# A hybrid decoder layer on eight cores: the decode tile is finished before the last prompt tile, and VectorE reads the HGRN heads out of PSUM

**Profile.** The page is one execution under the profiler, slowest core; times in us unless marked ns, Lnnn a source line. Parts: engine busy times, 40 slices in busy tenths (PEclk is TensorE's granted clock), DMA queues, the critical chain, the costliest instruction groups (busy, mean ns, idle before and its releaser), DMA issues.

```text
span 957.5 us, 20202 instructions; the slowest of 8 cores (948.0 to 957.5 us)
## 1 busy us (share of the span) xinstructions
PE 896.4 (94%) x5992; PEld 477.5 (50%) x5992; DVE 624.6 (65%) x1088; ACT 505.3 (53%) x1137; POOL 374.8 (39%) x726
## 2 busy tenths in 40 slices
PE   3987999999999999999898999999999999999996
PEld 3544555656565656544343444444444444444443
DVE  1945676767676767648766238886288872788822
ACT  4236766666667777565664126663066641566510
POOL 5005555555444444464332114443044430344400
PEclk9998999999999999998987899999999999999999
DMA  9996353333343333599989331001220011300012
GB/s 181 168 191 155 94 136 95 94 104 105 104 105 104 105 104 104 123 165 189 169 146 197 100 114 69 7 7 45 88 94 7 7 51 67 116 7 3 6 44 110
DMA packets 33048, 92.83 MB, mean 97 GB/s; under 512 B 3504, under 2 KB 9904, under 8 KB 32944
## 3 DMA queue, kind: packets, MB, share of 16 engines
q1 hardware_dynamic: 25632, 63.77, 21.3%
q0 software_dynamic: 7312, 27.79, 18.7%
HBM read 88.68 MB, written 30.65 MB: 125 GB/s over the span
## 4 chain that ended last, share of the span: by engine, by line
PE 49%; ACT 16%; issue 11%; DVE 10%; DMA 7%; POOL 6%; ACTq 1%; POOLq 0%; DVEq 0%; SPq 0%
PE ps L1174 17%; PE ps L1199 11%; PE ps L858 9%; PE ps L1032 6%; DVE cc L1866 4%; DMA RA_win<-w_in 4%; DVE cc L1869 4%; ACT cc L1523 3%; ACT og L1348 2%; PE ps L850 2%; DMA Sin<-ss 2%; ACT og L1346 1%; ACT ccS L1542 1%; ACT ff L1278 1%; ACT qkT L1333 1%
## 5 line engine op out<-in xcount | busy, mean ns | idle before, releaser
L1199 PE MATMUL ps<-h2T,RA_wfi 128*128 128x512 bf16 x1280 | 297.5, 388 | 10.9 <-DVE cc L1869 10.7
L1199 PEld LDWEIGHTS ps<-h2T,RA_wfi 128*128 128x128 bf16 x1280 | 123.7, 99 | 163.9 <-issue 43.4
L858 PE MATMUL ps<-RA_win,hT 128*128 128x512 bf16 x816 | 188.2, 381 | 2.7 <-DMA RA_win<-w_in 2.7
L1174 PE MATMUL ps<-Wfo,actT 128*128 128x512 bf16 x704 | 154.8, 383 | 0.0
L1866 DVE SCALAR_TENSOR_TENSOR cc<-ps,convw,cc 128x511 f32<-128x511 f32 x176 | 131.2, 745 | 35.8 <-ACT carry L1528 34.4
L1523 ACT ACTIVATE cc<-ps,convw 128x512 f32<-128x512 f32 x176 | 133.0, 779 | 23.6 <-PE ps L1199 22.8
L1869 DVE SCALAR_TENSOR_TENSOR cc<-ps,convw,cc 128x510 f32<-128x510 f32 x176 | 131.7, 749 | 18.7 <-DVE cc L1866 0.5
L804 POOL TENSOR_TENSOR actT<-cc,sgl 128x512 bf16<-128x512 f32 x88 | 103.3, 1174 | 74.5 <-DVE cc L1869 61.6
L858 PEld LDWEIGHTS ps<-RA_win,hT 128*128 128x128 bf16 x816 | 77.4, 98 | 86.2 <-issue 5.7
L1493 ACT ACTIVATE sgl<-cc 128x512 bf16<-128x512 f32 x88 | 55.4, 630 | 117.9 <-POOL cc L785 102.1
L1174 PEld LDWEIGHTS ps<-Wfo,actT 128*128 128x128 bf16 x704 | 69.3, 99 | 84.2 <-issue 7.1
(11 more groups left out here) (179 smaller groups left out, 1342.6 us busy)
## 6 DMA issues: line engine op xcount, KB each, us to landing
X<-x SPq DMA_DIRECT2D x18, 512.0 KB, 4.9
x1s<-X SPq DMA_DIRECT2D x17, 512.0 KB, 3.0
X<-x1s SPq DMA_DIRECT2D x17, 512.0 KB, 3.3
y<-X SPq DMA_DIRECT2D x17, 512.0 KB, 2.6
RA_win<-w_in POOLq DMA_DIRECT2D x8, 1024.0 KB, 26.7
Sin<-ss SPq DMA_DIRECT2D x16, 512.0 KB, 5.8
nss<-Sin SPq DMA_DIRECT2D x16, 512.0 KB, 4.8
RA_wfi<-w_fi POOLq DMA_DIRECT2D x8, 1024.0 KB, 22.9
```

The costliest lines, as they stand in the source:

```text
L858: ins = e.matmul(bank(bk), lhsT=hT[i % 3][:, k, :], rhs=Win[:, m, k, :], start=k == 0, stop=k == 7)
L1174: return e.matmul(bank(dbank(nd)), lhsT=lhs, rhs=Wfo[:, c, hf * 512:(hf + 1) * 512], start=c == 0, stop=c == 21)
L1199: ins = e.matmul(bank(f % 4), lhsT=w, rhs=h2T[:, :, k, :], start=k == 0, stop=k == 7)
```

**Starting point.**

| | us |
|---|---|
| time, median of 3 (lowest to highest) | 958.63 (958.07 to 958.79) |
| profiled execution, its own time | 959.12 |
| its span on the slowest core (of 948.0 to 957.5) | 957.5 |
| TensorE matmul (PE) busy | 896.4 (94%) |
| VectorE (DVE) busy | 624.6 (65%) |
| ScalarE (ACT) busy | 505.3 (53%) |
| GpSimd (POOL) busy | 374.8 (39%) |
| steps of the loop, 300 to 380 us: PE, DVE, ACT busy | 77.00, 57.05, 58.75 of 80 |

**Reference program.**

```python
h = rmsnorm(x); qa, fa, ia, ga, qb, kb, vb, gb = split(h @ w_in)         # 1024 -> 4096
f = lb + (1 - lb) * sigmoid(fa)
S_a[t] = diag(f[t]) S_a[t-1] + (1 - f[t]) ia[t]^T;  oa[t] = S_a[t]^T qa[t]     # HGRN2, 4 heads
S_b[t] = gamma S_b[t-1] + rope(kb)[t] vb[t]^T;      ob[t] = S_b[t]^T rope(qb)[t]  # retention, 4 heads
o = concat(rmsnorm_per_head(oa) * silu(ga), groupnorm_per_head(ob) * silu(gb))
x = x + o @ w_out                                                        # 1024 -> 1024
up = rmsnorm(x) @ w_ffn_in                                               # 1024 -> 2 x 2816
u, g = split(causal_depthwise_conv3(up)); x = x + (silu(g) * u) @ w_ffn_out
y = rmsnorm(x)            # returned with the new recurrent and convolution states
```

**Modification.**

- The HGRN heads' normalized readout is no longer written by ScalarE (`onx`) and then gated by VectorE; `ogx` on VectorE reads PSUM (the sample: `oS`), scales and gates in one instruction a head. The retention heads stay on ScalarE.
- `ogT` gets a semaphore count for each half, and the output projection waits for the second half only at its fifth matmul.
- In the loop the projection of `gb` and its silu come before those of `ga`.
- The sample's tile is finished before prompt tile 15: `nth` gives the new order, the sample has a third `mv` buffer, its transposed readout and projection use banks S0 and S1, and the pieces of the tail move to other chunks.
- At the start the load of `w_out` is issued after the last `w_in` block has landed, and `x` and state loads of SyncE leave one or two blocks earlier.
- The last `w_ffn_in` load becomes two, each with its own semaphore.
- The last tile's final norm squares, scales and stores in halves of 512 columns.

```diff
+    def nth(k):
+        return {15: 17, 16: 16}.get(k, k + 1)
...
+    def mvof(k):
+        return mv[2] if k == 16 else mv[k % 2]
     def ogbank(k):
-        return O1
+        return S0 if k == 16 else O1
+    def ybank(k):
+        return S0 if k == 16 else O0
@@ SyncE, start
-            e.wait_ge(l_win[GA], 16)
+            e.wait_ge(l_win[VB], 16)
             load_x(3)
             load_sin(0)
+            e.wait_ge(l_win[GA], 16)
+            load_sin(1)
             e.wait_ge(l_win[GB], 16)
-            load_sin(1)
             load_sin(2)
@@ GpSimd, start: the two loads of Wout move behind
             rp(0)
+            e.wait_ge(l_win[GB], 16)
+            for hf in range(2):
+                e.dma_start(out=Wout[:, hf]...)
@@ TensorE, output projection
-                    e.wait_ge(a_ogT, k + 1)
+                    e.wait_ge(a_ogT, 2 * nth(k) - 1)
...
                 for j in range(8):
-                    ins = e.matmul(bank(O0 + hf), ...)
+                    if hf == 0 and j == 4:
+                        e.wait_ge(a_ogT, 2 * nth(k))
+                    ins = e.matmul(bank(ybank(k) + hf), ...)
@@ TensorE, loop
+                Pgb(i)
                 Pga(i)
-                Pgb(i)
@@ TensorE, tail (before: Pog(14) at 1, Py(14) and Pu(15) at 2, Po(15) at 4, T2(14) at 6, Pog(15) at 8,
@@   Py(15) at 9, Pog(16) at 11, Py(16) at 12, T2(15) at 13, T2(16) at 16)
+   2: Pog(14), Pu(15)   3: Py(14)   5: Po(15)   6: Pog(16)   7: Py(16)   9: T2(14)
+   10: Pog(15)   11: Py(15)   13: T2(16)   16: T2(15)
@@ ScalarE: readout
                 for h in heads_:
-                    if h < 4:
-                        ins = e.activation(out=og[:, h, :], in_=src, func=AF.Identity, scale=m[:, 48 + h:49 + h])
-                    else:
+                    if h >= 4:
                         ins = e.activation(out=og[:, h, :], in_=src, func=AF.Identity, scale=..., bias=...)
...
-                e.activation(out=ogT[:, 0:4, :], in_=src[:, 0:4], func=AF.Identity, scale=nwa)
+                e.activation(out=ogT[:, 0:4, :], in_=src[:, 0:4], func=AF.Identity, scale=nwa).then_inc(a_ogT, 1)
                 e.activation(out=ogT[:, 4:8, :], in_=src[:, 4:8], func=AF.Identity, scale=nwb).then_inc(a_ogT, 1)
@@ ScalarE, loop
+                gbx(i)
                 gax(i)
-                gbx(i)
@@ VectorE: gate
             def ogx(k):
...
-                e.tensor_tensor(out=og[:], in0=og[:], in1=sg[gset(pos(k))][:], op=ALU.mult).then_inc(d_og, 1)
+                for h in range(4):
+                    src = quarter(O0, h) if k < 16 else oS[:, h, :]
+                    e.scalar_tensor_tensor(out=og[:, h, :], in0=src, scalar=mvof(k)[:, 48 + h:49 + h],
+                                           in1=sg[gset(pos(k))][:, h, :], op0=ALU.mult, op1=ALU.mult)
+                e.tensor_tensor(out=og[:, 4:8], in0=og[:, 4:8], in1=sg[gset(pos(k))][:, 4:8], op=ALU.mult
+                                ).then_inc(d_og, 1)
@@ VectorE, last tile's norm
-            yx(r)
+            xs = X[XS2[r % 3]]
+            e.wait_ge(p_yrs, r + 1)
+            for hf in range(2):
+                xh = xs[:, hf * 512:(hf + 1) * 512]
+                e.scalar_tensor_tensor(out=xh, in0=xh, scalar=st[:, 15:16], in1=wnf[...], ...).then_inc(d_y, 1)
```

More of the change, by code:

```diff
@@ L97, in build_program @@
     ES = mem.alloc("ES", [128, 4, 16], F32)
-    mv = [mem.alloc("mv", [128, 64], F32) for _ in range(2)]
+    mv = [mem.alloc("mv", [128, 64], F32) for _ in range(3)]
     pw = mem.alloc("pw", [128, 32], F32)
@@ L355, in build_program @@
         l_wout, l_wnf = [sem("l_wout%d" % i) for i in range(2)], sem("l_wnf")
-        l_wfi = [sem("l_wfi%d" % i) for i in range(10)]
+        l_wfi = [sem("l_wfi%d" % i) for i in range(11)]
         l_wfo = [sem("l_wfo%d" % i) for i in range(5)]
@@ L423, in store_x1 @@
             def store_x1(k):
-                e.wait_ge(d_x1, k + 1)
+                e.wait_ge(d_x1, nth(k))
                 e.dma_start(out=x1_d[k], in_=X[xslot(k)][:]).then_inc(o_x1[xslot(k)], 16)
@@ L429, in store_h2 @@
                 if 4 <= k < 16:
-                    e.wait_ge(d_h2, k + 1)
+                    e.wait_ge(d_h2, nth(k))
                     e.dma_start(out=h2_d[k], in_=h2st[:].rearrange("p k t -> p (k t)")).then_inc(o_h2, 16)
@@ L477, in sync @@
                 store_sin(u)
-            store_h2(14)
             e.wait_ge(d_S, 16)
@@ L481, in sync @@
                 e.dma_start(out=nhp_d[h] if h < 4 else nrp_d[h - 4], in_=S[:, h, :]).then_inc(o_s, 16)
+            store_x1(16)
+            store_h2(14)
             store_x1(15)
             store_h2(15)
-            store_x1(16)
             e.wait_ge(o_s, 16 * 8)
@@ L497, in store_sc @@
                             ).then_inc(o_sc[q % 2], 16)
-            e.wait_ge(a_xn2, 17)
+            e.wait_ge(a_xn2, nth(16))
             e.wait_ge(o_x1[1], 16 * 5)
@@ L506, in load_r @@
                     k = 13 + r
-                    e.wait_ge(a_xn2, k + 1)
+                    e.wait_ge(a_xn2, nth(k))
                     e.wait_ge(o_x1[XS2[r]], 16 * n_x1[XS2[r]])
@@ L534, in sync @@
                     e.wait_ge(d_y, r + 1)
-                    e.dma_start(out=y_d[n * 128:(n + 1) * 128, :], in_=X[XS2[r % 3]][:]).then_inc(o_y[r % 3], 16)
+                    if r < NT - 1:
+                        e.dma_start(out=y_d[n * 128:(n + 1) * 128, :], in_=X[XS2[r % 3]][:]).then_inc(o_y[r % 3], 16)
+                    else:
+                        e.dma_start(out=y_d[n * 128:(n + 1) * 128, 0:512], in_=X[XS2[r % 3]][:, 0:512]).then_inc(o_y[r % 3], 16)
+                        e.wait_ge(d_y, r + 2)
+                        e.dma_start(out=y_d[n * 128:(n + 1) * 128, 512:1024], in_=X[XS2[r % 3]][:, 512:1024]
+                                    ).then_inc(o_y[r % 3], 16)
                     if r + 3 < NT:
@@ L543, in sync @@
             for i in range(3):
-                e.wait_ge(o_y[i], 16 * ((NT - i + 2) // 3))
+                e.wait_ge(o_y[i], 16 * ((NT - i + 2) // 3 + (1 if i == (NT - 1) % 3 else 0)))
             e.wait_ge(o_nc, 16)
@@ L605, in rs2 @@
             def rs2(k_):
-                e.wait_ge(a_sq2, k_ + 1)
+                e.wait_ge(a_sq2, nth(k_))
                 k = own.mark(e.tensor_scalar(out=st[:, 5:6], in0=st[:, 4:5], scalar1=1.0 / 1024, scalar2=EPS, op0=ALU.mult,
@@ L621, in mvp @@
             def mvp(k):
-                m = mv[k % 2]
+                m = mvof(k)
                 te = tab[:, 16:24] if k == 16 else tab[:, 8:16]
@@ L626, in mvp @@
                 sm, df, vr, nh, s2 = pw[:, 0:8], pw[:, 8:16], pw[:, 16:24], pw[:, 24:28], pw[:, 28:32]
-                e.wait_ge(d_mv, k + 1)
-                if k >= 2:
+                e.wait_ge(d_mv, nth(k))
+                if 2 <= k < 16:
                     e.wait_ge(a_on, k - 1)
@@ L664, in pool @@
             rp(0)
+            e.wait_ge(l_win[GB], 16)
+            for hf in range(2):
+                e.dma_start(out=Wout[:, hf].rearrange("p k n -> p (k n)"), in_=w_out_d[:, hf * 4096:(hf + 1) * 4096],
+                            max_dma_last_dim=8192).then_inc(l_wout[hf], 16)
             rp(2)
@@ L700, in tail @@
             def tail(c):
-                if c == 3:
+                if c == -1:
+                    mvp(16)
+                elif c == 5:
                     rs2(14)
-                elif c == 4:
-                    mvp(15)
+                elif c == 6:
                     e.wait_ge(t_o, 16)
@@ L710, in tail @@
                     load_wfo(1, 9, 13)
-                elif c == 5:
-                    mvp(16)
+                elif c == 7:
+                    mvp(15)
                 elif c == 10:
-                    rs2(15)
+                    rs2(16)
                     e.wait_ge(d_og, 17)
@@ L718, in tail @@
                     e.wait_ge(t_y, 34)
-                    e.dma_start(out=Wfi[:, 16:20].rearrange("p c k a f -> p c (k a f)"), in_=w_fi_d[:, 18:22],
-                                max_dma_last_dim=8192).then_inc(l_wfi[9], 16)
+                    load_wfi(8)
+                    load_wfi(9)
                     load_wfo(3, 13, 19)
                 elif c == 13:
-                    rs2(16)
-                elif c == 16:
+                    rs2(15)
+                elif c == 17:
                     e.wait_ge(t_xn2, 17)
@@ L813, in pool @@
                 for n in DOWN[s]:
-                    yrs(r)
+                    if r < NT - 1:
+                        yrs(r)
+                    else:
+                        e.wait_ge(a_ysq, r + 1)
+                        k = own.mark(e.tensor_scalar(out=st[:, 13:14], in0=st[:, 8:9], scalar1=1.0 / 1024, scalar2=EPS,
+                                                     op0=ALU.mult, op1=ALU.add))
+                        e.wait_ge(own_p, k)
+                        e.wait_ge(a_ysq, r + 2)
+                        k = own.mark(e.tensor_scalar(out=st[:, 14:15], in0=st[:, 12:13], scalar1=1.0 / 1024,
```

(150 more changed lines are left out.)

16 lines of the change are left out of this document (6 added, 10 removed).

**After the run.** The kernel now needs 0.9% less time.

The change made the kernel faster: 949.64 us (median of 8, 948.95 to 951.18) against 958.35 us before (median of 8, 957.21 to 960.23), a ratio of 0.991 with a 95% interval of 0.990 to 0.9921. The profiled execution of after took 949.09 us, its span on the slowest core is 947.5 us (942.4 to 947.5). Further down, a few executions took 2 to 12% longer, with one half of the chip at a lower granted clock (two of ten with the order alone, one of four with the readout on ScalarE again, two of 26 of the kernel before): the ratios leave these out, the medians do not.

A forecast was written before the change was run, and what follows sets the result against it. The prediction took TensorE to bound the kernel, busy 896.4 of 957.5 us, with only its gaps to win: 6 us in the loop, 3 start, 2.5 seam, 0.5 end, 12 in sum, giving 946.6, told as 947 us (939 to 954).

The forecast's parts named there:

- the loop: Steady mixer loop, 110 to 405 us: TensorE's waits for ogT (5.4 us) and gate sg (2.0 us); 6 of 7.4 us won.
- the start: Start of the kernel: the sample's reads wait 8.3 us for the cast of loaded states; 3 us of it won.
- the seam: Passage into the FFN: TensorE waits 3.1 us for the last gated readout, 4.6 us for the convolution; 2.5 us won.
- the end: Last norm: square (1.06 us) runs half ahead, half the 1.28 us scaling leaves early; 0.8 us at most, 0.5 taken.
- VectorE has room: Steady loop: VectorE, busy 57 of 80 us, can take over the readout pieces that ScalarE loses.
- an estimate of 0.6 us: Steady loop: VectorE's estimated extra time per tile for the readout pieces taken from ScalarE, 0.6 us.
- The gate order: Steady loop: swapping the gates puts the awaited silu first, against TensorE's 2.0 us wait for sg before the f projection.
- The prediction's own objection: Start and loop: early state loads delay input weights and w_out, VectorE holds the scan, about 9 us: 962 us; slower 0.06.

**Why the prediction was right about the time, and wrong about where it came from.**

**The main cause.** The gain comes from two parts together: the sample's tile is finished ahead of the last prompt tile, and the last load of the FFN's input weights is split in two. With these two alone the kernel took 950.23 us, beside 955.29 us for the kernel before and 949.68 us for the whole change: 5.06 of 5.61 us. The order is the part that can't be left out: with everything but the order the kernel took 957.75 us beside 959.67 us, with waits of up to 4.1 us at the gated readout. By itself it didn't pay: with the order alone the kernel took 959.90 us beside 959.67 us before. TensorE, no longer held for 3.1 us by the last gated readout, came earlier to the last input weights and waited 5.0 to 6.1 us for them on three of the four cores at full clock; with the split that wait was gone on every core, as the first half of the load is there some 7 us sooner.

The split alone was not tried. Nor is it always needed: with the whole change but the load in one piece the kernel took 951.24 us beside 955.29 us, 4.05 us won. Why the order won that much there and nothing by itself is not settled. In the runs with the order alone, as in those of before beside them, cores 4 to 7 had a lower granted clock and set the time; on cores 0 to 3 the spans were 1.2 us shorter than before's in the mean.

**The sum was near, its terms were not.** The prediction of 947 us put 12 us down as 6 in the loop (the steady steps of the mixer), 3 at the start, 2.5 in the seam (from the first FFN matmul to the first down matmul) and 0.5 at the end; the time was 949.64 us, within the range of 939 to 954 us. In the traces, mean of the cores, the loop and the start together lost 1.2 us, the seam won 8.5 (107.4 to 98.9 us) and the end 0.7. That the time came out near is luck: the seam made up for more than half of what the loop and the start fell short, and about half of the seam's gain is by an estimate the clock's.

**The loop (forecast 6 us won, 2.4 us lost).** The step that failed was "VectorE has room": 57 of 80 us busy is an average, and VectorE's readout was put between the masked scores and the transposition, where TensorE waits. VectorE's four passes at 342 ns and one of 415 ns replace one of 691 ns, 1.1 us more a tile on that path where an estimate of 0.6 us, with no row behind it, had been put down, and TensorE waited 7.4 us for it in the loop, more than the 5.4 us for the copies of the transposed readout (ogT) that went away. With the readout back on ScalarE the twelve steps took 286.1 us against 287.4 us (cores 0 to 3). They did not fall below the 285.2 us of before on these cores, though the half-tile wait and the gate order were in place: TensorE then waited 7.2 us for VectorE's addition to the state.

The gate order failed in the same way. TensorE's 2.0 us before the f projection, for the gate, went away, and 4.3 us before the scores came in their place, in every kernel with the new gate order and in none with the old. In one step of either kernel (core 6) the scores start 0.68 us after ScalarE has copied qkT, which points to this copy as what they wait for; the gate order alone was not tried. Every wait that was taken away in the loop was found again at the next one. The loop also took 286.2 us with only the order of the tiles changed and two waits more on ScalarE and VectorE; whether these two waits cost the 1 us was not tried.

**The start (forecast 3 us won, none).** The early state loads did what was expected of them, 8.3 us of waiting became 1.6 us, and the first output projection came 5.5 us earlier (86.3 against 91.8 us, mean of the cores). The second came only 0.8 us earlier. The prediction's own objection, that the early state loads would delay the last input weights and that w_out would come late, was right in kind: the waits for the last input weights grew from 2.7 to 6.7 us and a new one for w_out came, 1.0 us on the slowest core. With the loads put back, the first FFN matmul came at 417.6 us against 418.3 us with the change, on the same four cores.

**The seam (forecast 2.5 us won, 8.5 us in the first traces).** The mechanism was named, the sample's tile in the wait of tile 15, but its size was not, and the split of the weight load was left out of the sum. On cores 0 to 3, and without a stretch of the lower clock of 0.81 that is told below, the seam took 102.3 us with everything but the order and 97.0 us with everything but the new start loads, run side by side (97.0 us too in the mean when the whole change was run again): there the order is worth 5.3 us. Its waits are one part of this: summed over the seam, TensorE's waits fell from 7.9 to 4.9 us in the first traces, mean of the cores, for the waits at the convolution went away with the one at the readout, and so did those for the last input weights, 1.5 to 4.8 us on cores 0 to 3 before.

The other part is that a wait can cost more than its length: behind the 3.1 us wait the granted clock was 0.50 for 3.4 us on core 4, and 512-column matmuls followed each other at 427 ns instead of 216 ns. The Trainium skill, page "TensorE: Matmul & The Clock Gate", section "Part 1: The HAM clock gate", has an idle TensorE go to half rate. The trace agrees on six of the eight cores, with its 0.50 behind that wait, and with 1.00 where the pieces were at most 1.3 us; on cores 2 and 7 the clock stayed at 1.00 behind the same wait.

Part of the 8.5 us belongs to no step. The kernel before had stretches at a granted clock of 0.81 in the seam (one from 439 to 453 us on core 4), the kernel after fewer, and when the change was run again there were none. These stretches differ from run to run, for the same kernel. By an estimate, the length of the stretches times the 0.19 that is missing, they took 6.5 us of the seam before and 2.2 us after, mean of the cores; those at 0.50, times a half, took 2.3 us and none. Beside runs of before with a higher clock (mean 0.990, against 0.983 in the first profile) the change won 5.6 us and not 8.7. That the 3.1 us between them are the clock's fits these estimates but is not shown.

**What gives the rest back.** Without the wait for the input weights TensorE reaches the down projection earlier and waits there for its weights: up to 4.0 us with the change where the kernel before had none. With the load in one piece again, the stretch up to the down projection took 102.9 us against 97.0 us, and the rest 419.1 us against 423.3 us, so that only 1.6 us were lost. The piece that is waited for leaves only when the last store of h2 has landed: in the kernel with the order and the split alone (core 1) this store, on SyncE's queue, took from 501.8 to 512.0 us, the load left at 512.6 and landed at 527.5 us, and TensorE went on at 527.8 us. The Trainium skill, page "Trainium Kernel Development and Optimization", section "Key Constraints", says that transfers of all queues run on the same 16 engines and interleave. The trace agrees: the 16 DMA engines are full in the seam, with a share of 1.03 to 1.05 in the windows from 439 to 474 us before and after, and 1.04 from 498 to 512 us around that store. The store landed within 2.0 to 4.5 us in the later steps of the loop, and took 10.2 us here, among the weight loads of GpSimd's queue.

**The end (forecast 0.5 us won, 0.7 us).** The last square fell from 1.06 to 0.63 us on the chain and half of the scaled rows leave early.

**What to carry to other kernels.**

Take the order of the waits, not the busy shares: before work is moved to an engine with room, look whether the new place lies between two instructions of the engine that sets the time. When one wait of that engine is removed, name the transfer or the result that it will meet next, and change both together; here the order and the split of a load were worth 5 us together, and the order with nothing else changed won nothing. A sum that comes out right is no proof of its terms, so set the stages of the two traces side by side, and the stretches of low clock in them too.

**What the runs showed of the hardware that was not expected.**

The granted clock has a level of 0.81 beside 0.50 and 1.00, neither 1.2 nor 2.4 GHz; matmuls of 512 columns then followed each other at 263 ns. It came in stretches, between which the clock was 1.00 while TensorE stayed busy, and the cores 0 and 1, 2 and 3, 4 and 5, 6 and 7 had theirs together. The Trainium skill, page "TensorE: Matmul & The Clock Gate", section "Part 1: The HAM clock gate", describes a current limit that takes a die to 13/16 of the clock when three of its cores run dense matmuls, and holds it while the load lasts. The level agrees (13/16 is 0.81); that it is held does not. On core 4 of the kernel before the clock was 0.81 from 439 to 453 us and 1.00 from 466 to 474 us, with TensorE busy throughout both, and it was 1.00 through 340 us of the later FFN:

```profile
560.00:900.00 340.00, 333.66 (x1789) 159.12 (x1788) 244.51 (x390) 168.58 (x448) 128.99 (x294) 1.00 0.13 45
```

With the change run again on all eight cores it didn't come at all.
